# An expert layer's results, stored from ScalarE's DMA queue in place of SyncE's

### What is the reference?

```python
def hier_moe(xn, w_rg, b_rg, w_re, b_re, w_gate, w_up, w_down):
    t = xn.reshape(-1, D_MODEL)
    ...
    def step(acc, xs):
        wg, wu, wd, c = xs
        hdn = jax.nn.silu(t @ wg) * (t @ wu)
        return acc + c[:, None] * (hdn @ wd).astype(jnp.float32), None
    ...
    acc, _ = lax.scan(step, acc0, (w_gate, w_up, w_down, combine.T.astype(t.dtype)))
```

### What was edited?

ScalarE itself starts the store of an expert's results. It waits until its copy has ended, and then issues the DMA; SyncE's stores of the 32 experts are gone. The store of further blocks (for experts with over 80 rows, `stored` given) stays with SyncE.

```diff
@@ y_copy @@
             act.activation(yout[k][0:BR, :], wideB[0:BR, :], ACT.Copy).then_inc(e_y, 1)
+            if not stored:
+                act.wait_ge(e_y, b + 1)
+                act.dma_start(scr_y[at(b * BR, BR), :], yout[k][0:BR, :]).then_inc(e_out[k], 16)
@@ block.sync @@
-            def y_store(b, k):
-                sp.wait_ge(e_y, b + 1)
-                sp.dma_start(scr_y[at(b * BR, BR), :], yout[k][0:BR, :]).then_inc(e_out[k], 16)
-
...
             with sp.Fori(2, EXPERTS // 2) as i:
                 for k in range(2):
                     next_load(2 * i + k, k)
-                    y_store(2 * i + k - 4, k)
-            for b in range(EXPERTS - 4, EXPERTS - 1):
-                y_store(b, b % 2)
...
             sp.dma_start(fgrow[:, :], A["final_row"]).then_inc(f_x, 16)
-            y_store(EXPERTS - 1, 1)
```

### What did one profiled run look like?

The page is one execution under the profiler, slowest core; times in us unless marked ns, Lnnn a source line. Parts: engine busy times, 40 slices in busy tenths (PEclk is TensorE's granted clock), DMA queues, the critical chain, the costliest instruction groups (busy, mean ns, idle before and its releaser), DMA issues.

```text
span 1360.1 us, 21355 instructions
## 1 busy us (share of the span) xinstructions
PE 1197.3 (88%) x8126; PEld 1063.7 (78%) x8126; DVE 755.0 (56%) x914; ACT 573.4 (42%) x756; POOL 122.1 (9%) x164
## 2 busy tenths in 40 slices
PE   4989999999999999999998999984499988998970
PEld 4989989999999999999998999984255555555540
DVE  4436465364563644636545545335477777777745
ACT  5434233232333333323323222224366776777642
POOL 0002030030200301103011000002200000000003
PEclk9999999999999999999998999996699999999995
DMA  5282221221222212212121234471899999999956
GB/s 192 78 246 70 78 74 61 69 83 55 74 67 72 78 55 74 83 64 86 48 69 34 92 103 136 147 285 40 302 328 341 347 354 350 351 350 353 349 156 219
DMA packets 50680, 218.06 MB, mean 160 GB/s; under 512 B 6064, under 2 KB 8720, under 8 KB 38352
## 3 DMA queue, kind: packets, MB, share of 16 engines
q1 hardware_dynamic: 41200, 194.05, 42.0%
q0 software_dynamic: 4080, 15.30, 3.3%
q10 hardware_dynamic: 5360, 8.17, 1.7%
HBM read 186.49 MB, written 31.00 MB: 160 GB/s over the span
## 4 chain that ended last, share of the span: by engine, by line
PE 70%; ACT 10%; DVE 7%; issue 6%; DMA 4%; POOL 1%; ACTq 1%; SPq 0%; DVEq 0%; POOLq 0%
PE proj L616 26%; PE proj L1348 7%; PE wideB L1369 7%; PE proj L998 5%; ACT ehi L1422 4%; PE wideB L382 4%; PE proj L941 4%; PE wideA L388 3%; PE wideA L1335 2%; PE small L998 2%; DMA wraw<-in_w_in 2%; PE wideB L395 2%; PE gram L365 1%; PE proj L1357 1%; POOL scr_rows L1797 1%
## 5 line engine op out<-in xcount | busy, mean ns | idle before, releaser
L616 PE MATMUL proj<-xnh,whi 128*128 128x288 f32 x1152 | 348.8, 303 | 11.8 <-DVE xnl L1884 6.6
L616 PE MATMUL proj<-xnh,wlo 128*128 128x288 f32 x1152 | 347.5, 302 | 0.0
L616 PE MATMUL proj<-xnl,whi 128*128 128x288 f32 x1152 | 346.0, 300 | 0.0
L1427 DVE TENSOR_TENSOR elo<-eraw,ehi 128x4096 fp32r<-128x4096 f32 x64 | 214.4, 3351 | 65.4 <-ACT ehi L1417 65.4
L616 PEld LDWEIGHTS proj<-xnh,whi 128*128 128x128 f32 x1152 | 217.9, 189 | 13.2 <-issue 6.0
L616 PEld LDWEIGHTS proj<-xnl,whi 128*128 128x128 f32 x1152 | 217.8, 189 | 0.0
L616 PEld LDWEIGHTS proj<-xnh,wlo 128*128 128x128 f32 x1152 | 217.7, 189 | 0.2
L628 DVE TENSOR_TENSOR wlo<-wraw,whi 128x1024 fp32r<-128x1024 f32 x72 | 92.6, 1287 | 66.9 <-ACT whi L624 66.9
L1417 ACT ACTIVATE ehi<-eraw 128x4096 fp32r<-128x4096 f32 x32 | 116.1, 3628 | 1.9 <-issue 1.9
L624 ACT ACTIVATE whi<-wraw 128x1024 fp32r<-128x1024 f32 x72 | 75.8, 1053 | 87.0 <-PE proj L616 68.0
L1348 PE MATMUL proj<-ehi,xbh 128*80 128x512 f32 x256 | 103.1, 403 | 4.8 <-issue 3.0
(11 more groups left out here) (315 smaller groups left out, 2173.9 us busy)
## 6 DMA issues: line engine op xcount, KB each, us to landing
wraw<-in_w_in SPq DMA_DIRECT2D x72, 512.0 KB, 3.4
eraw<-in_w_gate SPq DMA_DIRECT2D x32, 1024.0 KB, 6.6
eraw<-in_w_up SPq DMA_DIRECT2D x32, 1024.0 KB, 10.1
eraw<-in_w_down SPq DMA_DIRECT2D x32, 1024.0 KB, 10.1
wraw<-in_w_out SPq DMA_DIRECT2D x24, 512.0 KB, 3.6
xb<-scr_rows SPq DMA_DIRECT2D x32, 320.0 KB, 10.0
scr_y<-yout SPq DMA_DIRECT2D x32, 320.0 KB, 10.3
grow<-scr_row POOLq DMA_DIRECT2D x8, 640.0 KB, 4.5
```

The lines of the kernel that those rows point to most:

```text
L616: mm = pe.matmul(out, w[:, kc, :], x[:, kc, hh * HALF:(hh + 1) * HALF], start=(j == 0), stop=(j == 23))
L1427: dve.tensor_tensor(elo[k][:, cols], eraw[k][:, cols], ehi[k][:, cols].bitcast(F32), ALU.subtract)\
```

### How fast was the old version?

| what | value |
| --- | --- |
| time, median of 3 runs | 1371.96 us (1363.11 to 1372.83) |
| the profiled execution, its own time | 1361.81 us |
| span of the profiled execution | 1360.1 us |
| busy in the span: PE, DVE, ACT, POOL | 88%, 56%, 42%, 9% |
| expert stage, 1050 to 1100 us: busy PE, DVE, ACT | 45.49, 37.21, 35.12 us of 50 |
| the same stretch: DMA engines' busy share, rate | 1.02, 345 GB/s |

### Faster or slower?

New time over old: 1.032, so slower.

The changed kernel takes 1410.93 us (median of 4 runs, 1409.73 to 1422.75) where the kernel before takes 1371.76 us (now the median of 4 runs): 39.2 us more, a ratio of 1.032 with a 95% interval of 1.028 to 1.036. It is slower, as forecast, but by about twice the forecast 20 us, and above the stated range.

A forecast was written before the change was run, and what follows sets the result against it. The prediction took the expert stage as bound by a dependency loop through TensorE and ScalarE, not by DMA. It summed 1371.96 + 21.9 (delay) - 1.8 (end) = 1392.1 us, range 1377 to 1401.

The forecast's parts named there:

- The loop that sets the pace: Expert stage: down product, ScalarE's copy, rounding of next down weights, silu, next expert's products form one chain without slack.
- The size of the delay: Between ScalarE's copy and rounding: 0.63 us as in the mixer stage plus 0.10 lost overlap, 0.73 us per expert.
- The gain at the end: Last store, no longer behind the final norm's loads in SyncE's queue, lands sooner than 4.49 us: 1.8 us taken off.
- the step that multiplied the delay by 30: Expert stages: thirty have a copy followed by a rounding, so 30 x 0.73 = 21.9 us added.
- The rival that the transfers set the pace: Expert stage: transfers absorb ScalarE's delay, only the shorter tail is left, about 1370 us; chance of within 1%: 0.22.

### Why was the prediction right in its direction and wrong in its size?

The main cause of the measured outcome: the wait and the DMA issue that ScalarE now carries out between copying one expert's results and rounding the next expert's down weights lengthen TensorE's idle time in each expert's stage from 0.93 and 1.09 us in turn to 1.66 and 1.83, and in 18 of 29 stages the granted clock then falls from 2.4 to 1.2 GHz for part of the next 12 products, at 1.56 us each. This loss of clock, 28 us by the trace, is larger than the delay itself, 21 us. With TensorE's gap partly filled by products that nobody reads, and nothing else altered, the changed kernel took 1381.3 us in place of 1410.9, at a granted clock of 1.00 from 1050 to 1300 us.

**The loop that sets the pace was read rightly.** The prediction said that copy, rounding, silu and the next products form one chain without slack. A delay of 0.67 us between copy and rounding, made with a copy of constants and with no DMA moved, cost 1416.5 - 1372.1 = 44.4 us by the medians; the same store issued where ScalarE idles anyway cost nothing (1369.1 us against 1372.1).

**The size of the delay was right.** The prediction took it from another store of ScalarE's in the mixer stage: 0.73 us per stage, 21.9 us in all. From copy to rounding the changed kernel has 0.78 us more; at full clock, in the run with the filled gap, the stage grew by 0.70 us (11.59 against 10.89). With that filled gap the shorter executions (1380.9 to 1382.8 us) lie about 19 us above the shorter ones of the kernel before (1360.3 to 1363.1 us), and the prediction's sum was 20.1.

**The gain at the end was right in size, but its reason is not shown.** The last store lands in 2.68 us in place of 4.49, a gain of 1.81; the prediction took off 1.8, since the store would leave the queue in which it stood behind the loads for the final norm. But those loads moved too. SyncE, which no longer waits for results, issues the last of them at 1362.56 us, and it has landed at about 1373.0, before the store starts at 1374.43; before, it was issued at 1318.04 and landed at about 1327.4, while the store was under way from 1323.74. No run moved the queue without moving the loads, so the two are not told apart, and that the size fits is in part luck.

**What failed is the step that multiplied the delay by 30 and stopped there.** The sum was 30 times the delay less the gain at the end, with no term for TensorE's own products; that left them, without a reason, at the 2.8 to 3.0 us for 12 of the kernel before, as if their duration did not depend on how long TensorE had idled. Those had been measured at a granted clock of 1.00 from 1050 to 1300 us. The term that is missing is the clock: 18 halves at 4.46 us in place of 2.90, 18 x 1.56 = 28.0 us. With it the sum is 30 x 0.70 + 28.0 - 1.8 = 47.2 us. The two traces are 49.1 us apart, of which 1.95 us arise before the first expert's products (973.96 against 972.01 us), so the experts and the end account for 47.2.

The Trainium skill bears on this: in "TensorE: Matmul & The Clock Gate", under "A second HAM failure mode: psum-queue depth-cycling", it tells of another kernel, in bf16, in which short idle times of TensorE between groups of products came often enough to make its clock swing between the two levels. This case's trace agrees as to the idle times: with 1.65 to 1.83 us of them in every stage the granted clock was 0.90 from 1050 to 1300 us, with 0.93 to 1.09 us it was 1.00.

**Why the medians differ by 39 and not by 47.** The router stage, which the change does not touch, takes about 10 us more in some executions of one and the same kernel, at a granted clock of 0.50 from 920 to 940 us (for instance 16 products in 3.26 us in place of 1.71). The traces of both kernels have the shorter router stage. The median of the kernel before, 1371.8 us, lies 10 us above its trace, and that is put down to the longer one; it is inferred from the totals of the executions, which were not traced. Whether the edit shifts how often it occurs was not tried.

**The rival that the transfers set the pace fell.** The DMA engines were full before (1.00 to 1.02), and yet ScalarE's delay went straight into the time, while their share fell to 0.85. The Trainium skill ("Trainium Kernel Development and Optimization", under "Key Constraints") says that DMAs issued from SyncE's, ScalarE's and GpSimd's queues share the same 16 engines, and that issuing from several engines at once only saves the time that the sequencer takes to issue. The runs agree in so far as the other queue brought no more speed: with all 32 stores on ScalarE's queue, issued in its idle time, the kernel took 0.997 of the time before (0.994 to 1.000).

What stays open is why 11 of the 29 stages keep the clock up: three of them follow gaps of 1.45 to 1.53 us, but eight follow gaps of 1.66 to 1.85 us, as long as those ahead of the slow ones (1.81 us ahead of the products at 1131.94, which took 2.79 us). So the length of the one gap does not decide it. Nor was it tried whether the gap matters as one piece or only as part of TensorE's idle time in a stage; the products that filled it lessened both.

### What carries over to other kernels?

A DMA issue on a computing engine, right behind the operation whose result it stores, costs its wait, its issue and the lost overlap with the next operation, here 0.7 to 0.8 us; put it where its wait is over and that engine idles anyway, not between two operations of the chain that feeds TensorE. When a change lengthens TensorE's idle time inside a loop, ask what becomes of its clock, and add a term for products at half the clock, since it can exceed the delay itself. A few products without use in the gap are a cheap test of that: if they make the kernel faster, the clock was the loss.

### What was not expected of the hardware?

With a gap of 1.5 to 1.8 us in each stage of 11 to 13 us the granted clock fell in more than half of the stages (18 of 29 in the changed kernel, 17 of 29 with the delay alone), and it fell only when TensorE was back at work: in the changed kernel the first slow product starts 0.7 to 1.9 us after the start of the transposes (back at 1105.22, first slow product at 1106.25). With gaps of 0.93 and 1.09 us it never fell in this stage. And extra work made the kernel faster: four products of 128x128 constants per expert (1.05 us of TensorE's time) took 29.6 us off the changed kernel and nothing off the kernel before.
